# The up projection's plain-product chunks go from two to four

## The edit

Four chunks instead of two are computed with eight plain products, so chunks 2 and 3 take 128 matmuls instead of 112 and need neither weight sums nor combining sums. On DVE the convolutions and gated products of chunks 1 and 2 now stand between S4 and the last plain chunk, whose first two convolutions are followed by the weight sums of chunk 4; S3 follows the last product of chunk 3. The other engines follow NPLAIN through their loops.

```diff
-NPLAIN = 2
+NPLAIN = 4
 TAPS = [QUADS] * NPLAIN + [("22", "11", "12", "21")] * (NCH - NPLAIN)
...
             token_sum("S4", 0, 514)
             gated(0, 1)
-            conv(1, "11")
-            conv(1, "12")
+            for c in range(1, NPLAIN - 1):
+                conv(c, "11")
+                conv(c, "12")
+                gated(c, 0)
+                conv(c, "21")
+                conv(c, "22")
+                gated(c, 1)
+            c = NPLAIN - 1
+            conv(c, "11")
+            conv(c, "12")
             weight_sums(NPLAIN)
-            gated(1, 0)
-            e.wait_ge(s_m, product_value(1, "22"))
+            gated(c, 0)
+            e.wait_ge(s_m, product_value(c, "22"))
             token_sum("S3", 0, 514)
-            conv(1, "21")
-            conv(1, "22")
+            conv(c, "21")
+            conv(c, "22")
             for c in range(NPLAIN, NCH):
```

## The program it belongs to

```python
        u2 = rmsnorm(h, norm2_g[l])
        up = jnp.einsum('bsd,df->bsf', u2, w_up[l])                # (B, S, 2*D_FF)
        up = depthwise_conv_centred(up, conv_w[l], conv_b[l])
        gate, val = up[..., :D_FF], up[..., D_FF:]
        h = h + jnp.einsum('bsf,fd->bsd', jax.nn.silu(gate) * val, w_down[l])
...
    return rmsnorm(h, final_g)
```

## Where the time went without the edit

| | us |
|---|---|
| time before, median of 3 runs | 1452.41 (1451.75 to 1453.36) |
| the profiled execution's own time | 1453.34 |
| its span on the slowest core | 1451.4 (1446.5 to 1451.4 over the eight) |
| TensorE (PE) busy | 1388.0 (96%) |
| VectorE (DVE) busy | 1017.7 (70%) |
| ScalarE (ACT) busy | 532.2 (37%) |
| matmuls of the seven-product chunks, L1025, x4704 | 553.9 |
| idle of PE before them | 10.5, of which 9.7 released by L1817 on DVE |

### Its profile

One profiled execution on the slowest core, in us unless ns is written; L12 is line 12 of the kernel. 1 busy time (PEld: TensorE's weight loads), 2 busy tenths in 40 slices (PEclk: granted clock), 3 DMA queues, 4 the chain that ended last, 5 costly groups with the idle time before them and its releaser, 6 DMA issues.

```text
span 1451.4 us, 29175 instructions; the slowest of 8 cores (1446.5 to 1451.4 us)
## 1 busy us (share of the span) xinstructions
PE 1388.0 (96%) x10851; PEld 948.4 (65%) x10851; DVE 1017.7 (70%) x1673; ACT 532.2 (37%) x979; POOL 98.1 (7%) x149
## 2 busy tenths in 40 slices
PE   5899999999999999999999999999999999999996
PEld 2344444577669667777777777777777777777745
DVE  2157377644655558888898777777887777777787
ACT  3257351389882322233222222222222222222244
POOL 1112120000000000000000000000000000000000
PEclk9899999999999999999999999999999999999999
DMA  9997415212408601535555544455555445554446
GB/s 226 171 180 201 83 34 97 36 24 58 91 3 203 117 1 26 78 66 89 84 84 88 83 80 75 73 84 88 88 88 82 77 75 76 87 97 74 79 71 219
DMA packets 45484, 131.99 MB, mean 91 GB/s; under 512 B 4641, under 2 KB 13858, under 8 KB 45218
## 3 DMA queue, kind: packets, MB, share of 16 engines
q0 software_dynamic: 25200, 90.45, 40.0%
q1 hardware_dynamic: 19858, 38.63, 9.1%
q10 hardware_dynamic: 288, 1.05, 0.4%
HBM read 212.16 MB, written 8.39 MB: 152 GB/s over the span
## 4 chain that ended last, share of the span: by engine, by line
PE 81%; DMA 7%; DVE 6%; issue 3%; ACT 2%; DVEq 0%; POOL 0%; SPq 0%; ACTq 0%; POOLq 0%
PE psum L1025 34%; PE psum L1041 17%; PE psum L641 9%; PE psum L971 5%; PE psum L728 4%; PE psum L708 3%; PE psum L1092 3%; DMA arena<-xT_own 2%; DMA arena<-win 2%; PE psum L897 2%; DMA arena<-rope 1%; PE psum L1017 1%; PE psum L766 1%; DVE arena L1696 1%; DVE arena L1765 1%
## 5 line engine op out<-in xcount | busy, mean ns | idle before, releaser
L1025 PE MATMUL psum<-arena 128*128 128x258 bf16 x4704 | 553.9, 274 | 10.5 <-DVE arena L1817 9.7
L1025 PEld LDWEIGHTS psum<-arena 128*128 128x128 bf16 x4704 | 457.9, 98 | 114.9 <-issue 15.8
L1041 PE MATMUL psum<-arena 128*128 128x512 bf16 x1152 | 274.4, 379 | 0.0
L1346 ACT ACTIVATE arena<-arena 128x512 f32<-128x512 f32 x126 | 102.9, 817 | 441.6 <-DVE arena L1825 213.6
L641 PE MATMUL psum<-arena 128*128 128x512 bf16 (+1 forms) x864 | 192.6, 379 | 2.4 <-DMA arena<-win 2.4
L1041 PEld LDWEIGHTS psum<-arena 128*128 128x128 bf16 x1152 | 112.3, 97 | 103.0
L641 PEld LDWEIGHTS psum<-arena 128*128 128x128 bf16 (+1 forms) x864 | 81.8, 97 | 95.9 <-issue 2.8
L1278 ACT ACTIVATE arena<-psum 128x1024 bf16<-128x1024 f32 x128 | 129.4, 1024 | 20.7 <-PE psum L708 14.8
L1782 DVE TENSOR_TENSOR arena<-psum,arena 128x512 f32<-128x512 f32 x160 | 109.7, 685 | 18.9 <-PE psum L1041 18.9
L1765 DVE SCALAR_TENSOR_TENSOR arena<-arena 128x512 f32<-128x512 f32 x126 | 94.0, 746 | 39.0 <-ACT arena L1346 39.0
L1768 DVE SCALAR_TENSOR_TENSOR arena<-arena 128x512 f32<-128x512 f32 x126 | 94.7, 751 | 13.5 <-DVE arena L1765 0.5
(11 more groups left out here) (167 smaller groups left out, 1413.4 us busy)
## 6 DMA issues: line engine op xcount, KB each, us to landing
arena<-wup POOLq DMA_DIRECT2D x44, 1024.0 KB, 9.0
arena<-wdn POOLq DMA_DIRECT2D x32, 512.0 KB, 10.7
arena<-xT_nat SPq DMA_DIRECT2D x16, 513.0 KB, 13.1
arena<-win POOLq DMA_DIRECT2D x4, 2048.0 KB, 26.0
arena<-xT_oth SPq DMA_DIRECT2D x16, 512.0 KB, 5.5
arena<-wout POOLq DMA_DIRECT2D x4, 2048.0 KB, 22.8
arena<-xT_own SPq DMA_DIRECT2D x14, 513.0 KB, 9.6
arena<-rope SPq DMA_DIRECT2D x34, 128.0 KB, 4.4
```

Of the source, the lines that this page charges most:

```text
L1025: m = e.matmul(group(g)[:, h, :], weights[:, k, :], tokens[:, k, 256 * h:256 * h + 258], start=first and k == 0, stop=last and k == 7, ski ...
L1041: m = e.matmul(ps(6 + n % 2), w[:, j, c0:c0 + 128], actT[:, act_slot(cbase + j), t0:t0 + 512], start=j == 0, stop=j == nch - 1)
L1346: e.activation(quad_dst(quad), quad_src(c, quad)[:, :, 1:257], AF.Identity, bias=cb[:, ch:ch + 1], scale=cw[:, 3 * ch + 1:3 * ch + 2]).the ...
```

## Measured

New time over old: 0.9969, so close to no change.

| | before | after |
|---|---|---|
| median of all eight runs, us | 1452.16 | 1448.97 |
| median of the undisturbed runs, us | 1452.16 (all eight) | 1447.69 (five) |
| lowest to highest of them, us | 1451.22 to 1453.76 | 1447.13 to 1450.01 |
| profiled execution, span of the slowest core, us | 1451.4 | 1446.2 |
| PE busy, us | 1388.0 | 1386.8 |

In three of the eight runs of the changed kernel the cores of one die ran at a lower granted clock (1517 to 1689 us), a slower state that runs of the kernel before fall into as well, so only the other, undisturbed runs are compared. Their ratio is 0.9969, 95% interval 0.9958 to 0.998: 4.5 us less (2.9 to 6.1). Timed again later, with ten undisturbed runs of the changed kernel and twelve of the kernel before, the ratio was 0.9979 (0.9969 to 0.9989), 3.0 us less; the two intervals overlap.

The account below looks back on a forecast made before the run. TensorE was taken to bound plain chunks and DVE to hold up seven-product ones; 1.7 us from shorter chunks and 1.65 from the clock, with a down addition of at most 0.69 counted, gave 3.3 us less: 1449.1 us, range 1447.8 to 1451.0.

Parts of the forecast that it names:

- The share of the shorter chunks: Chunks 2 and 3 made plain: two plain chunks take 28.46 us where two seven-product chunks took 30.14, 1.7 us less.
- The share of the clock: After the second 2.17 us gap: 80 matmuls take 8.9 us instead of 10.55 without the clock fall, 1.65 us less.
- the way to chunk 1 taken as fixed: Ahead of chunk 1: no term for any change; the sum starts from chunk 3's m5 at 610.67 us.
- The sum for the stretch: Up to m5 of chunk 5: 639.13 plus at most 0.69 us, about 639.8 against 643.04, 3.3 us earlier.
- the shift: Behind m5 of chunk 5: the same loop follows, so the 3.3 us should reach the end.
- The risk named: Chunks 4 and 5: extra 3.6 us of matmuls paid in full, waits and clock fall only move; 1456.0 us, slower 0.04.

## Looking back

### Why the prediction was right in its mechanism and the time fell outside its range

**The main cause.** Two chunks in which DVE held up TensorE were replaced by chunks that TensorE runs through. A seven-product chunk without down tiles took 15.07 us, with a gap of 2.17 us before m5, the product that waits for the sum u2s on DVE; a plain chunk took 14.23 us, though it has 16 matmuls more. On top of that, the gaps had been followed by a fall of TensorE's clock from 2.4 to 1.2 GHz for a while on most cores (the granted clock was 0.50 from 624 to 626 us on core 1 of the first trace of the kernel before), and this too went with them. From the start of chunk 1 to m5 of chunk 5, "the stretch", the kernel before took 67.5 to 69.1 us in one trace and 66.5 to 69.5 in a second one, depending on the core, and the changed kernel 64.48 to 64.50 us on all sixteen cores of two traces.

**The share of the shorter chunks, forecast at 1.7 us: right.** With the gaps of the old kernel filled by matmuls of no use, so that the clock held, the stretch took 66.51 us, which is 2.02 us above the changed kernel. Of these, 2 x (15.07 - 14.23) = 1.68 us are the chunks. The other 0.35 us are chunk 5's shorter wait (1.06 against 1.41 us), and they seem to come back: on every core of the changed kernel the wait in chunk 11 is 0.92 to 0.94 us where it was about 0.6 before, and the part behind the stretch is 0.4 us longer on the mean of the cores (808.3 against 807.9). Why this small wait moves was not pursued. The timings alone would not tell the shares apart: the ratio to the kernel before was 0.9983 with the gaps filled, 0.9982 with three plain chunks and 0.9979 with four, each known to about 0.001. The stretches of the traces do.

**The share of the clock, forecast at 1.65 us: the mechanism was right, but its size is a matter of chance.** The prediction took one fall after the second gap, as one core showed it, for the rule. In the two traces of the kernel before there were cores with two falls, one or none. One fall behind the second gap cost 1.61 us in the matmuls but on most cores only 1.0 in the end, since TensorE's next wait for DVE was shorter by the rest (1.5 to 1.6 on two cores, where that wait shrank little or not at all); a core with two falls lost 2.3 to 2.9 (68.9 to 69.5 against 66.5 us). On the mean of the cores the falls cost 68.2 - 66.5 = 1.7 us in the first trace and 67.5 - 66.5 = 1.0 in the second, so that 1.65 met the first is in part luck.

**Two rival accounts fell.** That the clock falls at this stage whatever TensorE does is excluded by the old kernel with its gaps filled: no fall on any of the eight cores. That the fall needs the seven-product chunks or DVE's load is excluded by the changed kernel with waits of 3.75 us put ahead of plain chunks 2 and 3: there the clock fell on all eight cores, with DVE busy for a third of the time. With three plain chunks, where one gap of 2.17 us stays, the clock fell on four cores (stretch 66.3 to 66.9 us) and held on four (65.3). The Trainium skill, "TensorE: Matmul & The Clock Gate", section "A second HAM failure mode: psum-queue depth-cycling", describes a kernel that cycles through PSUM banks and in which TensorE idles briefly but often between groups of matmuls, so that its clock swings between the two levels. The traces agree that short idle times can be followed by a fall, with 10.57 us at a mean granted clock of 0.84 after a gap of 2.17 us; they also show that the same gap need not be, with 8.94 us at 1.00 on another core.

**The step that failed: the way to chunk 1 taken as fixed.** The prediction worked out on the slowest core of one trace what the stretch gains, 3.3 us, took everything ahead of it and behind it as unchanged, and so came to 1449.1 us, with a range of 1447.8 to 1451.0. When the slowest core reaches chunk 1 was thus put at nothing, without a reason. The sum for the stretch held: it gave 639.8 - 575.02 = 64.8 us, and 64.49 was measured (the 610.67 us in it are the start of chunk 3's m5, not of the chunk). But the time is that of whichever core ends last, and the latest start of chunk 1 lay at 575.0 us in the first trace of the unchanged kernel and at 572.3 in the second, and at 573.2 and 571.5 in the two of the changed one. Of the 5.2 us between the slowest cores' spans in the first pair of traces, 1.78 came from there. So the first timing showed 4.5 us (2.9 to 6.1) and the second 3.0 (1.6 to 4.5), where 3.3 were forecast. The first gave 1447.7 us, 1.4 below the forecast and just outside the range, whose lower edge left no room for this scatter: the unchanged kernel itself took 1452.2 us in that timing and 1450.1 and 1449.6 in two later ones. By stretch and rest together, on the mean of the cores, the change gives 876.18 - 872.82 = 3.4 us against the first trace of the kernel before and 875.39 - 872.82 = 2.6 against the second. Behind the stretch the prediction was off by less: the shift did not reach the end whole, about 0.4 us of it was lost there. Nothing in the diff stands ahead of chunk 1 in the program, but whether the change moves the way to chunk 1 by some tenths of a microsecond can't be told from these runs.

**The risk named, that waits and falls only move to chunks 4 and 5, did not come.** Chunk 4 had chunk 2's gap of 0.60 us, and in chunk 5 the wait, with down tiles ahead of it, was 1.06 us; the clock stayed at 1.00.

### What to carry to other kernels

An algorithm with fewer matmuls is only cheaper where something else fills TensorE's waits: here seven products cost 15.07 us beside DVE's sums and eight products 14.23, as long as there was no other matmul work to put between. Look for a fall of the granted clock behind each gap of TensorE, on every core and not on the slowest alone, and count it separately: a fall behind a gap of 2.17 us cost 1.0 to 1.6 us here. Matmuls of no use can buy it back: 20 of them in each of the two gaps left no fall on any core and brought the kernel before from 1450.1 to 1448.1 us. When a sum of 3 us is set against the time of the slowest of eight cores, give the range the scatter of when these cores arrive.

### What was not expected of the hardware

Gaps of about 2.2 us, 15 us apart, were followed by a fall of TensorE's clock on some cores and not on others in the same execution: after the first one on 10 of 24 cores (three traces), after the second on 12 of 16 (two traces; on two of the four cores without a fall there, both with a fall after the first gap, the second gap was only 1.76 and 1.93 us). Gaps of 3.75 us brought it on 8 of 8 the first time and 5 of 8 the second. Gaps of 0.60 us in the chunk ahead, and those of 1.41 us and less in chunk 5, were followed by none in the stretches read. At full clock the 128 matmuls of 258 columns took 14.23 us, 111 ns each. The Trainium skill, "TensorE: Matmul & The Clock Gate", section "Back-to-back issue gap", gives N / 2.4 + 2.5 ns for N columns at full clock as the gap of a matmul by itself, an estimate of 110 ns here, and says that a stream of weight loads and matmuls departs from it. The trace, in which every matmul has a weight load of its own, agrees with the formula.
